# Four reorderings at the passages between the stages of a hybrid encoder layer on eight cores

## The chip, the cores and the metric

The kernel runs on all 8 cores of one Trainium2 chip, four to a die. Each core takes one half of one of the four sequences (batch 4, 8192 tokens of 1024 features) and computes the layer's output for its 4096 tokens; to do so it also reads the other half for the state space part. The cores do not talk to each other. The metric is the device time of the slowest core in microseconds, taken as the median of several executions.

A core has five engines with a program each: TensorE (PE, matrix products into PSUM), VectorE (DVE), ScalarE (ACT), GpSimd (POOL) and SyncE (SP). Here SP and GpSimd issue the transfers (DMA). Engines wait for each other by semaphores, and a waiting instruction holds up everything behind it on its own engine.

## What is computed

For a layer with RMS norms in front, the reference does this (shapes: D_SSM = D_NA = 512, 8 heads of 64):

```python
hn = rms_norm(h, norm_pre[i])
proj = hn @ w_in[i]
u_s, z_s, q, k, v, z_n = jnp.split(proj, splits, axis=-1)
y_s = s5_bidirectional(u_s, ...)                      # 32 groups x 16 channels, 64 complex states
y_s = jax.nn.gelu(y_s.astype(hn.dtype))
y_s = y_s * jax.nn.sigmoid(y_s @ w_glu[i] + b_glu[i])
y_s = y_s * jax.nn.silu(z_s)
y_n = neighborhood_attention_2d(q, k, v, na_rpb[i]) * jax.nn.silu(z_n)
mix = jnp.concatenate([y_s, y_n], axis=-1) @ w_out[i]
h = h + rms_norm(mix, norm_post[i])
e = rms_norm(p[i] @ w_ple[i], ple_norm[i])
h = h + jax.nn.sigmoid(h @ w_ple_gate[i]) * e
```

The attention looks from every token of a (128 x 64) grid at a window of 8 rows x 16 columns of neighbours.

## The kernel before

The program is written engine by engine: each stage has a function per engine (`pe_prog`, `dve_prog`, `act_prog`, `pool_prog`, `sp_prog`), and the order in these functions is the order on the engine. Nothing is reordered by a scheduler. `then_inc` counts a semaphore up when an instruction is done, `wait_ge` makes the engine wait for a count. A PSUM buffer is taken, filled and emptied in a fixed sequence (`Banks`: `wait_empty`, `filled`, `wait_full`, `emptied`, `wait_read`).

There are four stages.

**Stage u** (`block_u`, to about 264 us): 16 tiles s = 0..15 of 512 tokens, alternating between the other half of the sequence and the own half. TensorE makes the projections u and, for the own half, z. VectorE evicts them, scaled by the token's norm (`evict`, L442), in halves 0 and 1. SP stores u to `u_d` in eight transfers per tile (L282) and z to `zs_d`. The discretised matrices of the state space part are built on the way and stored to `mats_d`. At s = 15 VectorE also multiplies the tile `xb[0]`, the 512 tokens ahead of the own half (the halo), by its norms (L565), for the keys and values of these tokens.

**Stage m** (`block_m`, to about 692 us): 17 groups k = 0..16. Group k handles two of the 32 channel groups of the state space part and eight units of the projections k, v, q, z_n ("unit" n is one 128-column slice of a 512-token tile; units 0 to 7 are k and v of the halo, 8 to 15 k and v of tile 0, 16 to 19 its q, 20 to 23 its z_n, and so on). The weights are wk, wv, wq and wn; the last is the gate weight for z_n. Each is loaded by GpSimd and then scaled in place by VectorE with the gain of the norm (`weights`, L1080, eight instructions). For a group VectorE does, in this order: evictions of units 0 to 4 of the group, with `matrices` (L1126), `angles` and, in even groups, `normed` (L1115, the norm of the next x tile) between them; the masks `lag0` (L1209) 0 and 1; `twist` (L1163); a unit; masks 2 and 3; a unit; `scan`; a unit; `untwist`; `cosines` (L1151). TensorE's product T for mask 2 (L1053) goes into the buffer that mask 0 has to empty. VectorE evicts the v units into the buffer `Vs` (L1090); at group 1, unit 12, it first waits until the halo's values in `Vs` are stored to `v_d` (L807).

**Stage a** (`block_a`, to about 855 us): attention in 144 items, by scores (PE L1459), exponential (ACT L1433), multiplication with the bias table (DVE L1520) and weighted sum (PE L1490). The bias table lies in four pieces in the x buffers; the last piece is loaded by GpSimd (L846) at the end of stage m and its exponential is taken at items 8 to 11 (ACT L1424). `M.last_stores` is the last y, q and z_n store of stage m. `scaled` (L1542) writes the finished attention output to `mixn`.

**Stage t** (`block_t`, the tail): 32 output tiles t of 128 tokens, with a lead: the GLU products of the state space part (L1765) run LEAD = 5 steps ahead, t = -5 to -1. Per step TensorE computes `out` (16 products; kt < 4 with the attention half `mixn`, kt >= 4 with the state space half `mixs`, L1742), `ple` (4 products, the embedding part, L1754), the GLU product five steps on, and the gate two steps back (L1775). ScalarE squares and sums `out` and `ple`, GpSimd makes the root (L1664), VectorE makes h (L1801), and the next step's `out` waits for h, because it uses the same PSUM buffer. VectorE makes the mixing tiles with L1817, L1820 and L1825; `out` of the first four tiles needs four of them.

## Time and profile before

| | us |
|---|---|
| median of 3 executions | 1168.93 |
| lowest, highest | 1167.21, 1216.22 |
| profiled execution | 1169.75 |
| its span, slowest core (core 4) | 1168.2 |
| spans of cores 0 to 7 | 1149.3, 1159.9, 1152.2, 1163.1, 1168.2, 1167.0, 1160.8, 1153.0 |
| busy on core 4: TensorE, VectorE, ScalarE, GpSimd | 992.2, 869.3, 641.2, 178.5 |
| from 300 to 345: TensorE, VectorE, DMA share | 35.4, 34.4, 0.52 |
| from 780 to 900 in two windows, TensorE | 39.1 of 50, 49.1 of 70 |

The span is the time from the first to the last instruction of a core. The profile is of one execution; its time is 0.8 us over the median. A busy TensorE is not one at its peak, since products are pipelined and the clock it is granted changes between 1.2 and 2.4 GHz (shown as 0.50 and 1.00). The busy shares are averages over stages that have different limits.

### The profile page before, as it was taken

To read this page: it belongs to the slowest core of one execution; us is meant where nothing else is said; L and a number is where in the kernel's file an instruction comes from. 1 tells how busy PE (TensorE), PEld (TensorE's weight loads), DVE (VectorE), ACT (ScalarE), POOL (GpSimd) and SP (SyncE) were. 2 spreads that over 40 slices of the span, in tenths; PEclk is the share of its full clock that TensorE was granted. 3 is DMA by queue.
4 is the path that set the end of the run, shared out by engine and by line. 5 is a ranking of instruction groups with operands and counts; after the bars stand their busy time and mean duration, and the time that the engine had idled before them with its cause. 6 is when DMAs were issued, how large, how long until landed. Compare 5 with 4: busy or idle time off the path is not lost.

```text
span 1168.2 us, 21148 instructions; the slowest of 8 cores (1149.3 to 1168.2 us)
## 1 busy us (share of the span) xinstructions
PE 992.2 (85%) x6388; PEld 494.9 (42%) x6480; DVE 869.3 (74%) x1360; ACT 641.2 (55%) x1022; POOL 178.5 (15%) x236
## 2 busy tenths in 40 slices
PE   4788957997699898898988977777768999999995
PEld 1333423444355454454644534434423444444442
DVE  0386938995787887878878636878857999999973
ACT  2336332433344554445556559999866666665642
POOL 2000000012000000000000000000002554555554
PEclk9889979998899999999999997989969999999998
DMA  9978995897824435344344396977474787677663
GB/s 128 217 144 153 170 198 124 192 212 165 157 91 118 127 102 168 110 118 115 103 138 143 81 248 233 230 214 194 93 170 110 171 181 172 165 190 187 140 158 108
DMA packets 119774, 182.22 MB, mean 156 GB/s; under 512 B 51952, under 2 KB 88816, under 8 KB 115696
## 3 DMA queue, kind: packets, MB, share of 16 engines
q1 hardware_dynamic: 111088, 136.43, 40.4%
q0 software_dynamic: 8576, 44.44, 24.4%
q8 instruction: 55, 0.90, 0.3%
q14 instruction: 55, 0.45, 0.2%
HBM read 153.69 MB, written 61.08 MB: 184 GB/s over the span
## 4 chain that ended last, share of the span: by engine, by line
PE 40%; DVE 29%; DMA 12%; issue 11%; ACT 5%; DVEq 1%; SPq 1%; POOL 1%; POOLq 0%; ACTq 0%
PE ps L1742 9%; PE ps L1775 9%; PE ps L968 6%; PE ps L1490 4%; DMA u_d<-sb_ust 3%; PE ps L1459 3%; DMA sb_cst<-cst 3%; PE ps L1754 2%; ACT sb_E L1433 2%; DVE sb_R L1177 2%; DVE sb_tt L1163 2%; DVE sb_ust L442 2%; PE ps L1765 2%; DVE sb_m L418 2%; DVE sb_MM L1126 2%
## 5 line engine op out<-in xcount | busy, mean ns | idle before, releaser
L407 PE MATMUL ps<-sb_x,sb_wu 128*128 128x512 bf16 x468 | 110.9, 393 | 19.1 <-DVE sb_ust L442 16.4
L1775 PE MATMUL ps<-sb_wgate,sb_h1T 128*128 128x512 bf16 x504 | 117.0, 383 | 4.9 <-ACT sb_sg L1717 4.4
L1433 ACT ACTIVATE sb_E<-ps 128x1024 bf16<-128x1024 f32 (+5 forms) x144 | 107.1, 809 | 3.5 <-PE ps L1459 3.2
L1520 DVE TENSOR_TENSOR sb_E<-sb_E,sb_x 128x1024 bf16<-128x1024 bf16 (+3 forms) x128 | 71.2, 594 | 39.8 <-ACT sb_E L1433 39.3
L1669 POOL TENSOR_TENSOR sb_et<-sb_et,sb_h 128x1024 f32<-128x1024 f32 x32 | 75.5, 2358 | 65.0 <-DVE sb_h L1805 57.1
L1459 PE MATMUL ps<-sb_Qb,sb_Kb 64*128 64x256 bf16 (+3 forms) x544 | 51.9, 264 | 38.4 <-ACT sb_E L1433 34.9
L1490 PE MATMUL ps<-sb_E,sb_Vb 128*64 128x256 bf16 (+4 forms) x1088 | 80.8, 268 | 2.1 <-DVE sb_E L1520 0.9
L407 PEld LDWEIGHTS ps<-sb_x,sb_wu 128*128 128x128 bf16 x480 | 48.1, 101 | 80.1 <-issue 27.7
L1775 PEld LDWEIGHTS ps<-sb_wgate,sb_h1T 128*128 128x128 bf16 x512 | 50.4, 99 | 66.5 <-issue 7.6
L1712 ACT ACTIVATE sb_h1b<-sb_h 128x1024 bf16<-128x1024 f32 x32 | 33.8, 1057 | 79.8 <-DVE sb_h L1805 79.8
L1742 PE MATMUL ps<-sb_wout,sb_mixn 128*128 128x512 bf16 x250 | 67.1, 387 | 9.5 <-DVE sb_h L1801 4.8
L968 PE MATMUL ps<-sb_x,sb_wk 128*128 128x512 bf16 x279 | 67.6, 385 | 4.9 <-DVE sb_Vs L1090 2.6
L407 PE MATMUL ps<-sb_x,sb_wz 128*128 128x512 bf16 x252 | 61.4, 400 | 11.1 <-DVE sb_ust L442 10.6
L966 PE MATMUL ps<-sb_wv,sb_x 128*128 128x512 bf16 x271 | 67.2, 386 | 0.8
L1742 PE MATMUL ps<-sb_wout,sb_x 128*128 128x512 bf16 x250 | 66.0, 386 | 0.5 <-issue 0.2
L968 PE MATMUL ps<-sb_x,sb_wn 128*128 128x512 bf16 x241 | 64.6, 411 | 0.8
L1490 PEld LDWEIGHTS ps<-sb_E,sb_Vb 128*64 128x64 bf16 x1088 | 48.3, 116 | 29.1 <-issue 27.2
L364 ACT ACTIVATE sb_sq<-sb_x 128x2048 bf16<-128x2048 bf16 x32 | 59.2, 1898 | 1.2 <-DMA sb_x<-xs 1.2
L968 PE MATMUL ps<-sb_x,sb_wq 128*128 128x512 bf16 x248 | 58.4, 379 | 1.5 <-DVE sb_Vs L1090 1.0
L1817 DVE SCALAR_TENSOR_TENSOR sb_x<-sb_tzs,sb_x 128x512 bf16<-128x512 bf16 x32 | 53.5, 1671 | 5.8 <-ACT sb_tzs L1697 5.8
L1801 DVE SCALAR_TENSOR_TENSOR sb_h<-ps,sb_rr,sb_npost 128x1024 f32<-128x1024 f32 x32 | 41.0, 1280 | 21.2 <-POOL sb_rr L1664 21.2
L932 ACT ACTIVATE sb_Ts<-ps 128x384 bf16<-128x384 f32 x64 | 29.3, 485 | 44.5 <-PE ps L1054 44.5
(201 smaller groups left out, 2025.7 us busy)
## 6 DMA issues: line engine op xcount, KB each, us to landing
sb_xo<-xo SPq DMA_DIRECT2D x32, 512.0 KB, 5.5
out<-sb_et SPq DMA_DIRECT2D x32, 512.0 KB, 5.7
sb_x<-xs POOLq DMA_DIRECT2D x15, 1024.0 KB, 14.0
sb_x<-xn POOLq DMA_DIRECT2D x9, 1024.0 KB, 12.1
u_d<-sb_ust SPq DMA_DIRECT2D x128, 64.0 KB, 8.7
sb_Ub<-u_d SPq DMA_DIRECT2D x32, 256.0 KB, 4.4
v_d<-sb_Vs SPq DMA_DIRECT2D x9, 768.0 KB, 6.7
sb_Vb<-v_d SPq DMA_DIRECT2D x9, 768.0 KB, 8.9
```

What stands on the lines that cost most here:

```text
L364: q.activation(out=sq[s % 2][:, 4 * h:4 * h + 4, :], in_=xb[s % NX][:, 4 * h:4 * h + 4, :], func=AF.Square).then_inc(s_sq, 1)
L407: ins = q.matmul(B.pair(k)[:, (ct % 2) * 512:(ct % 2) * 512 + 512], lhsT=w[:, kt, ct * 128:(ct + 1) * 128], rhs=x[:, kt, :], start=(kt == ...
L966: ins = q.matmul(B.f32(k), lhsT=x[:, kt, cs], rhs=wv[:, kt, :], start=(kt == 0), stop=(kt == 7))
L968: ins = q.matmul(B.f32(k), lhsT=W[nm][:, kt, cs], rhs=x[:, kt, :], start=(kt == 0), stop=(kt == 7))
L1433: B.emptied(k, q.activation(out=E[n % NE][:, 0:2 * m].rearrange("p (h m) -> p h m", h=2), in_=B.pair(k).rearrange("p (h m) -> p h m", h=2) ...
L1459: ins = q.matmul(B.pair(k)[:, 512 * h + kb * nq:512 * h + kb * nq + nq], lhsT=Kb[(i + kb) % 3][rows, hp, 128 * s:128 * s + 128], rhs=rhs, ...
L1490: ins = q.matmul(ps[rows, o0:o0 + c7], lhsT=lhsT, rhs=E[n % NE][:, x0:x0 + c7], start=(n % 4 == 0 and kb == 0), stop=(n % 4 == 3 and kb == ...
L1520: q.tensor_tensor(out=ev, in0=ev, in1=tv, op=ALU.mult).then_inc(s_prob, 1)
L1669: q.tensor_tensor(out=et[u % NO][:], in0=et[u % NO][:], in1=h1[u % NH][:], op=ALU.add).then_inc(s["fin"], 1)
L1742: ins = q.matmul(B.pair(k)[:, 512 * h:512 * h + 512], lhsT=lhsT, rhs=X.wout[:, (kt + 4) % 8, 512 * h:512 * h + 512], start=(kt == 0), stop ...
L1775: ins = q.matmul(B.pair(k)[:, 512 * h:512 * h + 512], lhsT=h1T[t % 2][:, kt, :], rhs=X.wgate[:, kt, 512 * h:512 * h + 512], start=(kt == 0 ...
L1817: q.scalar_tensor_tensor(out=z, in0=tz[n % 2][:], scalar=1.0, in1=z, op0=ALU.add, op1=ALU.mult).then_inc(s["yz"], 1)
```

## The change

The same work is done, in another order, at four places.

1. Passage from stage u to stage m. At s = 15 the halo's normalisation stands behind the eviction of u's half 1; `matrices(1)` stands behind `cosines(0)`, past both z evictions.
2. Start of stage m. GpSimd waits for the halo's value store (`d_v`) between the loads of wq and wn, and with wn everything behind it in GpSimd's program waits. VectorE scales wq in group 1 behind mask 3 instead of ahead of mask 0, and wn at the start of group 2.
3. Passage from stage m to stage a. SP issues the last stores before the loads of z_n for i = 1 and q for i = 2.
4. Start of the tail. wple is loaded at m = 7 of stage a instead of m = 33. TensorE waits for the whole of `mixn`, for wout and wple, then computes ple(0) and the attention half of out(0), then the GLU lead; out(0) at t = 0 has only its state space half left.

```diff
@@ stage u, VectorE
-                if s == 15:
-                    e.wait_ge(s_halo, 15)
-                    P.d_x[0].wait(e, 3)
-                    for h in range(2):
-                        ...
                 if s in d_chunk:
                     bchunk(d_chunk[s])
...
                 evict("u", s, 1)
+                if s == 15:
+                    e.wait_ge(s_halo, 15)
+                    P.d_x[0].wait(e, 3)
+                    for h in range(2):
+                        ...
                 ahead(e, q, s)
@@ stage m, GpSimd
             d_w["q"].start(q.dma_start(out=wq[:], in_=dr["wq"]))
+            d_v.wait(e, 0)
             d_w["n"].start(q.dma_start(out=wn[:], in_=dr["wn"]))
@@ stage m, VectorE
-                if s == 15:
-                    matrices(1)
...
             cosines(0)
+            matrices(1)
             for k in range(17):
+                if k == 2:
+                    weights("n", wn, P.npre)
                 for i in range(5):
                     unit(8 * k + i)
...
-                if k == 1:
-                    weights("q", wq, npre8)
-                    weights("n", wn, P.npre)
                 if k < 16:
                     lag0(k, 0)
                     lag0(k, 1)
...
                 if k < 16:
                     lag0(k, 2)
                     lag0(k, 3)
+                if k == 1:
+                    weights("q", wq, npre8)
                 unit(8 * k + 6)
@@ stage a, SP
+            M.last_stores(e, q)
             loadz(q, 1)
             loadq(q, 2)
-            M.last_stores(e, q)
             M.stored(e)
@@ stage a, GpSimd
+                if m == 7:
+                    X.d["wple"].start(q.dma_start(out=X.wple[:], in_=dr["wple"]))
...
-                elif m >= 9 and m % 2 and g == 12:
-                    X.d["wple"].start(q.dma_start(out=X.wple[:], in_=dr["wple"]))
@@ tail, TensorE (out and ple are the loops of before as functions)
             e.wait_ge(A.s_nz, 36)
             e.wait_ge(A.s_ln, 71)
+            X.d["wout"].wait(e, 3)
+            e.wait_ge(A.s_mix, 36)
+            ple(0)
+            B.wait_empty(e, ("out", 0))
+            for h in range(2):
+                out(0, h, range(4))
             for t in range(-LEAD, 34):
-                if t == 0:
-                    e.wait_ge(A.s_mix, 36)
                 if 0 <= t < 32:
...
+                        ins = out(t, h, range(8) if t else range(4, 8))
                     B.filled(k, ins)
...
+                if 1 <= t < 32:
+                    ple(t)
```

The program's order shows the second place so. On VectorE, the rows from the eviction of unit 12 (`sb_Vs`, the first row) in group 1, before:

```order
L1090 CAST sb_Vs<-ps 128x4x2x64
L1080 TENSOR_SCALAR sb_wq<-sb_wq,sb_npre 128x512 x8
L1080 TENSOR_SCALAR sb_wn<-sb_wn,sb_npre 128x512 x8
L1209 TENSOR_TENSOR sb_tm<-ps,sb_cst 128x128
L1213 SCALAR_TENSOR_TENSOR sb_tm<-sb_cst,sb_tm 128x128
L1209 TENSOR_TENSOR sb_tm<-ps,sb_cst 128x128
L1213 SCALAR_TENSOR_TENSOR sb_tm<-sb_cst,sb_tm 128x128
L1163 TENSOR_TENSOR sb_tt<-ps,sb_rt 128x384 x4
L1090 CAST sb_Vs<-ps 128x4x2x64
L1209 TENSOR_TENSOR sb_tm<-ps,sb_cst 128x128
L1216 TENSOR_TENSOR sb_Ts<-sb_tm 128x128
L1209 TENSOR_TENSOR sb_tm<-ps,sb_cst 128x128
```

and now:

```order
L1089 CAST sb_Vs<-ps 128x4x2x64
L1208 TENSOR_TENSOR sb_tm<-ps,sb_cst 128x128
L1212 SCALAR_TENSOR_TENSOR sb_tm<-sb_cst,sb_tm 128x128
L1208 TENSOR_TENSOR sb_tm<-ps,sb_cst 128x128
L1212 SCALAR_TENSOR_TENSOR sb_tm<-sb_cst,sb_tm 128x128
L1162 TENSOR_TENSOR sb_tt<-ps,sb_rt 128x384 x4
L1089 CAST sb_Vs<-ps 128x4x2x64
L1208 TENSOR_TENSOR sb_tm<-ps,sb_cst 128x128
L1215 TENSOR_TENSOR sb_Ts<-sb_tm 128x128
L1208 TENSOR_TENSOR sb_tm<-ps,sb_cst 128x128
L1215 TENSOR_TENSOR sb_Ts<-sb_tm 128x128
L1079 TENSOR_SCALAR sb_wq<-sb_wq,sb_npre 128x512 x8
```

The two scalings are gone from in front of the first mask (`sb_tm`); that of wq stands behind the fourth mask. The end of VectorE's group 1 and the start of group 2 now read:

```order
L1186 TENSOR_TENSOR sb_tt<-sb_R,sb_rt 128x256 x4
L1193 TENSOR_TENSOR sb_Hs<-sb_tt 128x256
L1195 TENSOR_TENSOR sb_Hs<-sb_tt 128x256
L1150 TENSOR_SCALAR sb_rt<-sb_yb 128x384
L1079 TENSOR_SCALAR sb_wn<-sb_wn,sb_npre 128x512 x8
L1125 TENSOR_TENSOR sb_MM<-sb_cst,sb_sc 128x512 x4
L1137 TENSOR_SCALAR sb_yn<-sb_cst,sb_fr 128x256
```

The scaling of wn stands between the cosines (`sb_rt`) and the matrices (`sb_MM`) of the next group.

On SP, from the last load for items ahead of the stage to the first load of the next round, before:

```order
L1365 DMA sb_Kb<-k_d 128x2048
L1368 DMA sb_Vb<-v_d 128x3072
L1374 DMA sb_Zb<-zn_d 128x2048
L1371 DMA sb_Qb<-q_d 128x2048
L794 DMA y_d<-sb_ysb 128x512 x2
L810 DMA q_d<-sb_Qg 128x2048
L811 DMA zn_d<-sb_zg 128x2048
L810 DMA q_d<-sb_Qg 128x2048
L811 DMA zn_d<-sb_zg 128x2048
L1365 DMA sb_Kb<-k_d 128x2048
L1371 DMA sb_Qb<-q_d 128x2048
```

and now:

```order
L1366 DMA sb_Kb<-k_d 128x2048
L1369 DMA sb_Vb<-v_d 128x3072
L794 DMA y_d<-sb_ysb 128x512 x2
L810 DMA q_d<-sb_Qg 128x2048
L811 DMA zn_d<-sb_zg 128x2048
L810 DMA q_d<-sb_Qg 128x2048
L811 DMA zn_d<-sb_zg 128x2048
L1375 DMA sb_Zb<-zn_d 128x2048
L1372 DMA sb_Qb<-q_d 128x2048
L1366 DMA sb_Kb<-k_d 128x2048
L1372 DMA sb_Qb<-q_d 128x2048
```

The third `sb_Zb` and `sb_Qb` loads moved behind the six stores; nothing else did.

On TensorE, the start of the tail, behind the last weighted sum, before:

```order
L1493 MATMUL ps<-sb_E,sb_Vb 64x32
L1765 MATMUL ps<-sb_x,sb_wglu 128x512 x20
L1742 MATMUL ps<-sb_wout,sb_mixn 128x512 x4
L1742 MATMUL ps<-sb_wout,sb_x 128x512 x4
L1742 MATMUL ps<-sb_wout,sb_mixn 128x512 x4
L1742 MATMUL ps<-sb_wout,sb_x 128x512 x4
L1754 MATMUL ps<-sb_wple,sb_pT 128x512 x4
L1765 MATMUL ps<-sb_x,sb_wglu 128x512 x4
```

and now:

```order
L1494 MATMUL ps<-sb_E,sb_Vb 64x32
L1745 MATMUL ps<-sb_wple,sb_pT 128x512 x4
L1732 MATMUL ps<-sb_wout,sb_mixn 128x512 x8
L1778 MATMUL ps<-sb_x,sb_wglu 128x512 x20
L1732 MATMUL ps<-sb_wout,sb_x 128x512 x8
L1778 MATMUL ps<-sb_x,sb_wglu 128x512 x4
L1732 MATMUL ps<-sb_wout,sb_mixn 128x512 x4
L1732 MATMUL ps<-sb_wout,sb_x 128x512 x4
```

Twelve products stand in front of the 20 of the GLU lead, and eight are left of tile 0 behind it.

## Rows read from the trace of the kernel before

**Rows 1.** The page, the chain that ended last, share of the span.

```profile
PE 40%; DVE 29%; DMA 12%; issue 11%; ACT 5%; DVEq 1%; SPq 1%; POOL 1%; POOLq 0%; ACTq 0%
```

**Rows 2.** Timeline of VectorE, 262 to 344: start, duration, instruction, [idle before it, releaser].

```profile
262.39 1.22 DVE L442 TENSOR_TENSOR sb_ust<-ps,sb_rs 128x1024 bf16<-128x1024 f32 x1
...
313.43 0.69 DVE L1090 CAST sb_Vs<-ps 128x512 bf16<-128x512 f32 x1 [5.69 <-DMA v_d<-sb_Vs]
...
316.14 2.19 DVE L1080 TENSOR_SCALAR sb_wn<-sb_wn,sb_npre 128x512 bf16<-128x512 bf16 x8
318.24 0.28 DVE L1209 TENSOR_TENSOR sb_tm<-ps,sb_cst 128x128 f32<-128x128 f32 x1
...
333.02 0.35 DVE L1151 TENSOR_SCALAR sb_rt<-sb_yb 128x384 f32<-128x384 f32 x1
...
343.42 0.29 DVE L1209 TENSOR_TENSOR sb_tm<-ps,sb_cst 128x128 f32<-128x128 f32 x1 [0.41 <-DVE sb_zg L1102]
```

**Rows 3.** DMA issues, 285 to 302: transfer, queue, size, us to landing.

```profile
sb_wq<-wq POOLq DMA_DIRECT2D x1, 1024.0 KB, 11.9
sb_wn<-wn POOLq DMA_DIRECT2D x1, 1024.0 KB, 18.4
sb_x<-xn POOLq DMA_DIRECT2D x1, 1024.0 KB, 19.6
v_d<-sb_Vs SPq DMA_DIRECT2D x1, 768.0 KB, 13.3
```

**Rows 4.** DMA issues, 334 to 342.

```profile
v_d<-sb_Vs SPq DMA_DIRECT2D x1, 768.0 KB, 6.2
```

**Rows 5.** Timeline of TensorE, 264 to 345.

```profile
268.64 0.91 PE L1031 MATMUL ps<-sb_MM,sb_mt 128*128 128x512 bf16 x2 [4.02 <-DVE sb_zst L442]
269.34 3.30 PE L968 MATMUL ps<-sb_x,sb_wk 128*128 128x512 bf16 x8
...
282.57 1.03 PE L984 MATMUL ps<-sb_Ub,sb_Bs 128*64 128x256 bf16 x4 [3.42 <-DMA sb_Ub<-u_d]
...
329.95 1.89 PE L968 MATMUL ps<-sb_x,sb_wq 128*128 128x512 bf16 x8
...
336.67 1.67 PE L968 MATMUL ps<-sb_x,sb_wn 128*128 128x512 bf16 x7
...
343.86 0.22 PE L1053 MATMUL ps<-sb_Cs,sb_mt 128*128 128x128 bf16 x1 [0.69 <-DVE sb_tm L1209]
```

**Rows 6.** Timeline of ScalarE, 309.

```profile
309.40 0.85 ACT L932 ACTIVATE sb_Ts<-ps 128x384 bf16<-128x384 f32 x2
```

**Rows 7.** Timeline of ScalarE, 702.

```profile
702.72 0.95 ACT L1424 ACTIVATE sb_x<-sb_x 128x896 bf16<-128x896 bf16 x1 [3.64 <-DMA sb_x<-tab]
```

**Rows 8.** Windows: PE, PEld, DVE, ACT, POOL busy (x), clock, DMA share, GB/s.

```profile
704.00:710.00 6.00, 4.44 (x64) 2.77 (x64) 2.72 (x8) 5.70 (x12) 0.00 (x0) 0.50 1.01 402
```

**Rows 9.** Timeline of SP's queue, 263.

```profile
263.84 5.19 SPq L282 DMA_DIRECT2D u_d<-sb_ust  x8
```

**Rows 10.** Timeline of TensorE at the start of the tail, 857 to 879.

```profile
857.94 5.77 PE L1765 MATMUL ps<-sb_x,sb_wglu 128*128 128x512 bf16 x15 [5.30 <-ACT sb_x L1680]
...
869.79 1.87 PE L1742 MATMUL ps<-sb_wout,sb_mixn 128*128 128x512 bf16 x4 [3.90 <-DVE sb_x L1825]
...
873.05 1.03 PE L1742 MATMUL ps<-sb_wout,sb_mixn 128*128 128x512 bf16 x4
...
874.78 1.03 PE L1754 MATMUL ps<-sb_wple,sb_pT 128*128 128x512 bf16 x4
...
878.76 1.02 PE L1742 MATMUL ps<-sb_wout,sb_mixn 128*128 128x512 bf16 x4 [2.09 <-DVE sb_h L1801]
```

**Rows 11.** Timeline of ScalarE, 859.

```profile
859.14 0.63 ACT L1680 ACTIVATE sb_x<-sb_x 128x512 bf16<-128x512 bf16 x1 [1.72 <-DMA sb_x<-y_d]
```

**Rows 12.** Timeline of VectorE, 853 and 862.

```profile
853.38 1.26 DVE L1542 TENSOR_TENSOR sb_mixn<-sb_nz,sb_rd 128x256 bf16<-128x256 f32 x2
...
862.05 0.69 DVE L1825 SCALAR_TENSOR_TENSOR sb_x<-sb_th,sb_x 128x512 bf16<-128x512 bf16 x1
```

More of the change, by code:

```diff
@@ L559, in dve_prog @@
                                         op0=ALU.mult).then_inc(P.s_wk, 1)
-                if s == 15:
-                    e.wait_ge(s_halo, 15)
-                    P.d_x[0].wait(e, 3)
-                    for h in range(2):
-                        xs = xb[0][:, 4 * h:4 * h + 4, :]
-                        q.tensor_tensor(out=xs, in0=xs, in1=P.rsn[:, 0, :].unsqueeze(1).broadcast_to([128, 4, 512]),
-                                        op=ALU.mult).then_inc(P.s_hn, 1)
                 if s in d_chunk:
@@ L576, in dve_prog @@
                 evict("u", s, 1)
+                if s == 15:
+                    e.wait_ge(s_halo, 15)
+                    P.d_x[0].wait(e, 3)
+                    for h in range(2):
+                        xs = xb[0][:, 4 * h:4 * h + 4, :]
+                        q.tensor_tensor(out=xs, in0=xs, in1=P.rsn[:, 0, :].unsqueeze(1).broadcast_to([128, 4, 512]),
+                                        op=ALU.mult).then_inc(P.s_hn, 1)
                 ahead(e, q, s)
@@ L1722, in pe_prog, with out, ple @@
             e = c.pe.on(q)
+            def out(t, h, kts):
+                j, qr = t // 4, t % 4
+                for kt in kts:
+                    if kt < 4:
+                        lhsT = X.mixn[:, kt, 512 * j + 128 * qr:512 * j + 128 * qr + 128]
+                    else:
+                        lhsT = mixs[j % 2][:, kt - 4, 128 * qr:128 * qr + 128]
+                    ins = q.matmul(B.pair(("out", t))[:, 512 * h:512 * h + 512], lhsT=lhsT,
+                                   rhs=X.wout[:, (kt + 4) % 8, 512 * h:512 * h + 512], start=(kt == 0), stop=(kt == 7))
+                return ins
+            def ple(t):
+                k = ("ple", t)
+                X.d["wple"].wait(e, 0)
+                X.d["pT"].wait(e, 3)
+                B.wait_empty(e, k)
+                if t >= 1:
+                    e.wait_ge(s["e"], t)
+                for h in range(2):
+                    for kt in range(2):
+                        ins = q.matmul(B.pair(k)[:, 512 * h:512 * h + 512], lhsT=X.pT[:, kt, 128 * t:128 * t + 128],
+                                       rhs=X.wple[:, kt, 512 * h:512 * h + 512], start=(kt == 0), stop=(kt == 1))
+                B.filled(k, ins)
             e.wait_ge(A.s_nz, 36)
             e.wait_ge(A.s_ln, 71)
+            X.d["wout"].wait(e, 3)
+            e.wait_ge(A.s_mix, 36)
+            ple(0)
+            B.wait_empty(e, ("out", 0))
+            for h in range(2):
+                out(0, h, range(4))
             for t in range(-LEAD, 34):
-                if t == 0:
-                    e.wait_ge(A.s_mix, 36)
                 if 0 <= t < 32:
-                    j, qr = t // 4, t % 4
+                    j = t // 4
                     k = ("out", t)
-                    X.d["wout"].wait(e, 3)
                     e.wait_ge(s["mix"], 4 * j + 4)
```

19 lines of the change are left out of this document (removed).

## The prediction

> **What bounds the kernel now.** I read the views in the order of their width. The chain of waits comes first [rows 1]: 40% of the span is TensorE, 29% VectorE, 12% DMA. No engine is the limit of all stages; a moved instruction is worth what the wait at its own place is worth. Core 4 sets the span, 1168.2 us, and all numbers below are of that core. Second, for each of the four places that the diff touches, the timelines of the engines that wait there.
>
> *Place one, groups k=1 and k=2 of the middle stage.* VectorE evicts V unit 12 at 313.43 after 5.69 us of idleness, put down to the value store v_d [rows 2]. That store was issued at 300.0 and took 13.3 us [rows 3]; with no GpSimd load in flight a later one took 6.2 us [rows 4]. In flight with the slow one were wn (286.0+18.4 = 304.4) and the next x tile (293.6+19.6 = 313.2) [rows 3]: the store landed, at 313.3, with the second of them. Behind the eviction stands the scaling of wq and wn, 2.19 us for wn and as much for wq, which has the same shape [rows 2], and only then the small masks (L1209) for which TensorE waits.
>
> *Place two, the end of the first stage.* TensorE waits 4.02 us for the z evictions, and then 3.42 us more for the tile Ub [rows 5].
>
> *Place three, the start of attention.* ScalarE waits 3.64 us for the last table piece [rows 7].
>
> *Place four, the start of the tail.* TensorE starts the first GLU product at 857.94 at the low clock, stands still 3.90 us until VectorE has made the fourth mixing tile, and then runs 16 products of tile 0 until 874.78, half of them at the low clock; the next tile starts at 878.76, when VectorE has its h [rows 10].
>
> **The change part by part.**
>
> *wn behind the value store.* GpSimd now issues wn, and behind it in its program the x tile, only once v_d has landed. Nothing of GpSimd's is in flight at 300.0, since wq landed at 285.5+11.9 = 297.4 [rows 3]. The store then takes between 6.2 [rows 4] and 13.3 us [rows 3]; I take 6.2, since its conditions are nearest: landed at 306.3. VectorE is free at 307.7 (313.43 less 5.69, [rows 2]), so its wait goes whole. What is late next is ScalarE: the masks need its evictions, which run from 309.40, the first of the two done near 309.9 [rows 6]. So the first mask moves from 318.24 to 309.9, 8.3 us.
>
> *Scaling of wq and wn moved.* Both still run, wq behind the fourth mask of k=1, wn at the start of k=2. VectorE works without a real gap from 318.24 to the first mask of k=2 at 343.42, 25.2 us [rows 2]. Now twice 2.19 = 4.4 us of scaling lie inside this stretch: 309.9+25.2+4.4 = 339.5. **The gain at that point is 3.9 us, not 8.3.** TensorE needs wq for the q units, the second of which started at 329.95 [rows 5]; VectorE now scales wq ahead of the scan, about halfway between 309.9 and the end of k=1 at 327.2 (below), some 9 us earlier than TensorE asked for it, so no loss lies there. TensorE needs wn at unit 20; VectorE's scaling ends near 329.4. From there TensorE is 7.3 us ahead of its old start of that unit (336.67), while the mask comes only 3.9 us earlier: its old stall of 0.69 [rows 5] becomes about 4.
>
> *The clock.* Where TensorE had stood still for 4.02 us, the next eight products took 3.30 us against 1.89 for such a group at 329.95 [rows 5]: 1.4 us more, at the 1.2 GHz level of the clock instead of 2.4. The new stall is of the same length. The price lies between 0 (VectorE has the next masks to make meanwhile) and 1.4; I take 0.6. **Place one: 3.9-0.6 = 3.3 us**, with 2.5 and 3.9 as bounds.
>
> *Does wn come in time?* Issued at 306.9, it takes 11.9 (wq, first in its queue) to 18.4 us (wn, behind wq) [rows 3]: landed between 318.8 and 325.3. VectorE reaches the scaling when it has made the cosines: 333.02+0.3 [rows 2] less 8.3 plus wq's 2.2, that is 327.2. The cover is 1.9 us at the worst. The x tile behind wn is read five groups later. SP's loads for k=2 now run beside wn and x and may land as late as they, at 325. From the second q unit at 329.95 to the stall at 343.2 TensorE has 13.2 us of work [rows 5]; 325.4+13.2 = 338.6 is still ahead of the mask at 339.5, so that costs nothing.
>
> *Last states evicted first.* The halo's normalisation moves behind the eviction of u at s=15, and the building of matrices(1) behind both z evictions. TensorE's 4.02 us stall shrinks. What is late next is Ub, at 282.57, whatever was done before [rows 5]; its chain starts with SP's eight u_d stores at 263.84, directly behind other loads that it had to issue first, while the eviction ended at 262.39+1.22 = 263.6 [rows 2, 9]. An earlier eviction thus releases nothing. I take 0; the upper bound is the 3.42 us wait, and a loss is excluded, since the halo tile is later only inside the same wait.
>
> *Last stores ahead of two loads.* SP issues y, q and zn stores before Zb(1) and Qb(2). These two are read 20 us later or more. For the table piece to land sooner the queue would have to run dry, but the DMA engines are busy 1.01 of the time even from 704 to 710, after it landed [rows 8]. I take 0; bounds 0 and 3.64. The Trainium skill, DMA: Bandwidth & Descriptors, Queues, rings and completion order, says that an engine takes turns between its queue rows packet by packet; by that rule the order inside SP's row leaves GpSimd's share alone, and the term would be exactly 0 where the wait's row alone allows 3.64.
>
> *The tail's lead.* New in front of the five GLU products: four ple products of tile 0 and its eight products of the attention half. They start when the last scaled tile is there, 853.38+1.26 = 854.6 [rows 12]. Eight at the low clock took 3.26 us (869.79 to 873.05) [rows 10], so twelve take 4.9: the GLU lead starts at 859.5 to 859.8 instead of 857.94. Is that covered? ScalarE waited for the y tile until 859.14 [rows 11], and VectorE used the first GLU result only at 862.05 [rows 12]. A product at 859.8 gives that result by 861.3 and ScalarE's 0.7 us ends at 862: just in time even at the low clock. The chain of five mixing tiles on VectorE keeps its pace, so tile 0's second half starts at 869.8 as before, or up to 0.6 earlier, since wple no longer competes with the y tile. It has 8 products instead of 16 and no ple in between; after nearly 4 us of idleness all 8 run at 1.2 GHz: 3.26 us instead of 4.99 (869.79 to 874.78), 1.7 us. With half of the 0.6 added, **place four: 2.0 us**. Bounds: 0.5 (if the emptier TensorE is at the low clock for tile 1 too, 1.7 us of the same kind) and 3.5. The wple load itself moves into the middle of attention, where nothing waits for it.
>
> **The sum.** 3.3+0+0+2.0 = 5.3 us from the profiled execution's 1169.75: 1164.4. This execution lies 0.8 us over the median of the three runs, 1168.93. Prediction: **1163.6**.
>
> **The rivals.**
> 1. *wn comes late, place one gives nothing.* A wait for wn takes the place of the wait for v_d. It would need a landing at 327.2+3.3 = 330.5, 23.6 us after the issue; the longest in the rows is 19.6 [rows 3]. For it speaks that wn and x now meet all of SP's loads. Time: 1168.9-2.0 = 1166.9. Chance 0.10.
> 2. *wn comes so late that the kernel is slower.* The scaling of wn stands at the head of VectorE's k=2, before matrices, halo and eviction, so every microsecond beyond 327.2 goes through whole. From a landing at 332.5 on (3.3+2.0 us late) both gains are gone; at 338 the time is 1168.9+5.5 = 1174.4. What could do it is the issue side: GpSimd now writes wn's and x's descriptors while VectorE is at work without a gap, as it was when x was issued at 293.6. The 19.6 us of x are the nearest row and lie 6 short of the 25.6 needed. Chance 0.05. The Trainium skill, SBUF — State Buffer, SBUF: two separate sides, states such a rule: a VectorE instruction in a two-port mode locks GpSimd out, and its descriptors wait.
> 3. *The store isn't held up by the GpSimd loads.* Then it lands at 313 as before, wn is issued only at 313.9 and lands 326 to 332; 4.4 us of scaling moved later is all that happens, and place one ends between 0 and a small loss. Time 1166.9 to 1168.9. Against it: the 6.2 us [rows 4]. Chance 0.08.
> 4. *The two places priced at 0 pay.* If Ub's chain or the table moves, 3.4 and 3.6 us at most: 1163.6-7.0 = 1156.6 to 1161. For it: on some cores SP may be ahead of the eviction, and one profile shows one order of arrival. Chance 0.22.
>
> The forecast itself (1161 to 1166) has 0.50; what is left, 0.05, is anything else. The range 1156 to 1168.8 leaves out rival 2, and about half of what is beyond the upper end of 4 and of the unnamed. A measurement of this kernel can tell 2%, 23 us, from no change; none of the cases reaches that far. Faster 0.02, same 0.96, slower 0.02.
>
> **What would show it.** Value store in about 6 us; no VectorE idleness before V unit 12; first mask of k=1 some 8 us and of k=2 some 4 us earlier, relative to that store's issue; a TensorE stall of about 4 us before it; Ub's wait grown to 5 or 6 us; the table's wait unchanged; GLU lead begun with 12 products before it, tile 0's second half in 3.3 us, tile 1 about 2 us earlier relative to the end of attention. I am wrong if wn's scaling waits for its load, if the store still takes over 10 us, or if the stall in k=2 drags the following groups.

## The result, and the profile after

The changed kernel takes 1165.26 us in the median of 18 runs (1159.94 to 1228.76), the kernel before 1168.88 us in 18 runs of the same series. The ratio of the two is 0.9969, with a 95% interval from 0.9954 to 0.9984: 3.6 us less, between 1.9 and 5.4. Some runs of most kernels (here those of 1216.31 and 1228.76 us) have one die at a lower granted clock and are left out of the ratios, which are therefore not exactly the quotients of two medians. Predicted were 1163.6 us, 5.3 less than before, in a range from 1156.0 to 1168.8.

The profiled execution is 1165.32 us long. Its slowest core is now core 7 and no longer core 4; this list of the cores (span, mean granted clock of TensorE) is why no single pair of cores can be compared over the whole program:

```profile
core 4: 1154.4 us, clock 0.949
...
core 6: 1144.4 us, clock 0.951
core 7: 1163.8 us, clock 0.943
```

Nineteen us lie between cores 6 and 7 of one execution. They arise mostly before the places of this change: the scaling of wv by VectorE, the last step that both kernels have at the same place, begins between 236.3 and 249.9 us after the start. So I cut the timeline of VectorE on each core into stretches and take means over the eight cores. The stretches are: from the scaling of wv (line `weights("v", ...)`) to the first mask of k=0 (A); to the first mask of k=1 (B); to that of k=2 (C); from the end of the last product of `mixn`, which ends attention, to h of tile 0 (D); and to h of tile 2 (E). The means over the eight cores, in us:

| kernel | A | B | C | D | E | ratio to before, 95% interval |
|---|---|---|---|---|---|---|
| before | 35.5 | 29.6 | 25.2 | 22.4 | 16.0 | |
| changed | 36.1 | 22.2 | 29.7 | 20.6 | 17.9 | 0.9969 (0.9954 to 0.9984) |

What lies between C and D (masks of k=2 to the end of attention, some 511 us) differs by 0.6 us in the means and moves by more than that from profile to profile (509.6 to 512.2 over all kernels here); the last 231.0 us, from h of tile 4 to that of tile 31, are 0.4 shorter.

**Place one** is seen in VectorE's timeline on core 4 (columns: start us, duration us, engine, line, operation, operands, count; in brackets the idle time before it and what ended it). It answers to [rows 2]:

```profile
299.88 0.69 DVE L1089 CAST sb_Vs<-ps 128x512 bf16<-128x512 f32 x1
302.20 0.29 DVE L1208 TENSOR_TENSOR sb_tm<-ps,sb_cst 128x128 f32<-128x128 f32 x1 [1.63 <-ACT sb_Ts L933]
...
308.76 2.19 DVE L1079 TENSOR_SCALAR sb_wq<-sb_wq,sb_npre 128x512 bf16<-128x512 bf16 x8
...
319.70 2.18 DVE L1079 TENSOR_SCALAR sb_wn<-sb_wn,sb_npre 128x512 bf16<-128x512 bf16 x8
...
331.93 0.29 DVE L1208 TENSOR_TENSOR sb_tm<-ps,sb_cst 128x128 f32<-128x128 f32 x1 [0.41 <-DVE sb_zg L1101]
```

The 5.69 us in front of V unit 12 are gone. The mask behind it waits 1.63 us for ScalarE's eviction, which the prediction named as late next. Both scalings run without a wait. From mask to mask it is 331.93-302.20 = 29.7 us. The DMA issues of the same core from 286 to 300 us (KB, us to landing) answer to [rows 3]:

```profile
sb_wn<-wn POOLq DMA_DIRECT2D x1, 1024.0 KB, 9.5
sb_x<-xn POOLq DMA_DIRECT2D x1, 1024.0 KB, 16.7
v_d<-sb_Vs SPq DMA_DIRECT2D x1, 768.0 KB, 5.1
sb_mt<-mats_d SPq DMA_DIRECT2D x1, 256.0 KB, 17.6
```

The store takes 5.1 us, on all cores 3.2 to 6.7, mean 4.4; before it took 7.5 to 14.3, mean 12.4. What now pays is SP's load of `mt` for k=2, with 17.6 us beside wn and x: TensorE waits for it, and runs the first q products at the low clock, as its timeline shows. With the 1.23 us that it waits for the first mask at 332.36, this is the stall of about 4 us that the prediction had in one piece. The mask at 331.93 is not moved by it:

```profile
315.77 0.61 PE L1032 MATMUL ps<-sb_MM,sb_mt 128*128 128x512 bf16 x2 [2.68 <-DMA sb_mt<-mats_d]
316.22 3.51 PE L969 MATMUL ps<-sb_x,sb_wq 128*128 128x512 bf16 x8
```

**From u to m** TensorE's timeline on core 4 has one long stall in place of the two of [rows 5], and the Ub products behind it are slow:

```profile
266.98 1.89 PE L967 MATMUL ps<-sb_wv,sb_x 128*128 128x512 bf16 x8
274.08 1.03 PE L985 MATMUL ps<-sb_Ub,sb_Bs 128*64 128x256 bf16 x4 [5.21 <-DMA sb_Ub<-u_d]
274.91 0.63 PE L988 MATMUL ps<-sb_Ub,sb_Bs 128*64 128x128 bf16 x4
```

On core 7, the slowest, the same wait lies on the chain that ended last. Of that chain (start us, us, what) the pieces around it are:

```profile
261.87 0.47 SPq L781
...
262.49 0.36 SPq L282
...
266.74 0.42 SPq L282
...
267.20 9.92 DMA u_d<-sb_ust
...
277.61 3.56 DMA sb_Ub<-u_d
...
281.41 1.03 PE ps L985 x4
```

VectorE had evicted that u at 259.3. SP issued loads until 262.3, then its eight stores until 267.2, and the last took 9.9 us to land.

**The tail** on core 4 answers to [rows 10]. Attention ends at 840.98+1.26 = 842.2:

```profile
842.70 1.86 PE L1745 MATMUL ps<-sb_wple,sb_pT 128*128 128x512 bf16 x4 [2.45 <-DVE sb_mixn L1543]
844.36 2.40 PE L1732 MATMUL ps<-sb_wout,sb_mixn 128*128 128x512 bf16 x8
846.60 2.98 PE L1778 MATMUL ps<-sb_x,sb_wglu 128*128 128x512 bf16 x12
...
856.57 3.57 PE L1732 MATMUL ps<-sb_wout,sb_x 128*128 128x512 bf16 x8 [3.15 <-DVE sb_x L1838]
...
863.96 1.02 PE L1732 MATMUL ps<-sb_wout,sb_mixn 128*128 128x512 bf16 x4 [2.11 <-DVE sb_h L1814]
...
871.73 1.02 PE L1732 MATMUL ps<-sb_wout,sb_mixn 128*128 128x512 bf16 x4 [2.42 <-DVE sb_h L1814]
872.59 1.81 PE L1732 MATMUL ps<-sb_wout,sb_x 128*128 128x512 bf16 x4
```

Tile 1 starts 21.7 us behind the end of attention, where it was 878.76-854.64 = 24.1. Tile 2, at 871.73, drops to the low clock.

### The profile page after: what moved, and what is told of

Same layout as the page of the kernel before. It is cut to its first block, busy times and chain, and to the rows that moved or that the text cites. A ratio compares the mean times of both kernels' runs of the same rounds, so it can differ in the third digit from the quotient of the medians.

```text
span 1163.8 us, 21241 instructions; the slowest of 8 cores (1144.4 to 1163.8 us)
## 1 busy us (share of the span) xinstructions
PE 1001.1 (86%) x6480; PEld 496.0 (43%) x6480; DVE 870.8 (75%) x1360; ACT 641.2 (55%) x1022; POOL 177.6 (15%) x236
## 3 DMA queue, kind: packets, MB, share of 16 engines
q0 software_dynamic: 8576, 44.44, 23.7%
## 4 chain that ended last, share of the span: by engine, by line
DVE 35%; PE 33%; issue 12%; DMA 10%; ACT 5%; DVEq 2%; SPq 1%; POOL 1%; POOLq 0%; ACTq 0%
PE ps L1732 7%; PE ps L1788 6%; PE ps L969 5%; PE ps L1491 4%; PE ps L1460 3%; DMA u_d<-sb_ust 3%; DMA sb_cst<-cst 3%; DVE sb_R L1176 2%; DVE sb_tt L1162 2%; DVE sb_MM L1125 2%; ACT sb_E L1434 2%; DVE sb_ust L442 2%; PE ps L1745 2%; DVE sb_x L1830 2%; DVE sb_m L418 2%
## 5 line engine op out<-in xcount | busy, mean ns | idle before, releaser
L407 PE MATMUL ps<-sb_x,sb_wu 128*128 128x512 bf16 x480 | 114.5, 399 | 18.6 <-DVE sb_ust L442 14.1
L1460 PE MATMUL ps<-sb_Qb,sb_Kb 64*128 64x256 bf16 (+3 forms) x544 | 52.3, 265 | 39.6 <-ACT sb_E L1434 36.1
L969 PE MATMUL ps<-sb_x,sb_wn 128*128 128x512 bf16 x256 | 70.4, 427 | 1.3 <-DVE sb_wn L1079 1.3
L1732 PE MATMUL ps<-sb_wout,sb_x 128*128 128x512 bf16 x256 | 68.4, 392 | 2.7 <-DVE sb_x L1838 2.7
L407 PE MATMUL ps<-sb_x,sb_wz 128*128 128x512 bf16 x256 | 58.9, 387 | 8.3 <-DVE sb_ust L442 8.3
L1491 PEld LDWEIGHTS ps<-sb_E,sb_Vb 128*64 128x64 bf16 x1088 | 48.4, 116 | 29.4 <-issue 27.6
```

Source lines behind the costliest of these rows:

```text
L407: ins = q.matmul(B.pair(k)[:, (ct % 2) * 512:(ct % 2) * 512 + 512], lhsT=w[:, kt, ct * 128:(ct + 1) * 128], rhs=x[:, kt, :], start=(kt == ...
L969: ins = q.matmul(B.f32(k), lhsT=W[nm][:, kt, cs], rhs=x[:, kt, :], start=(kt == 0), stop=(kt == 7))
L1460: ins = q.matmul(B.pair(k)[:, 512 * h + kb * nq:512 * h + kb * nq + nq], lhsT=Kb[(i + kb) % 3][rows, hp, 128 * s:128 * s + 128], rhs=rhs, ...
L1491: ins = q.matmul(ps[rows, o0:o0 + c7], lhsT=lhsT, rhs=E[n % NE][:, x0:x0 + c7], start=(n % 4 == 0 and kb == 0), stop=(n % 4 == 3 and kb == ...
L1732: ins = q.matmul(B.pair(("out", t))[:, 512 * h:512 * h + 512], lhsT=lhsT, rhs=X.wout[:, (kt + 4) % 8, 512 * h:512 * h + 512], start=(kt == ...
```

## The experiments

All ratios are to the kernel before, measured beside each kernel. Its own median moved from series to series (1168.9, 1166.3, 1164.4, 1167.1), and the intervals are 4 to 7.5 us wide, so an edit worth 2 or 3 us is read in the stretches and only the larger ones in the time. The stretches of one profile vary too where nothing was edited. B+C is 54.8, 54.4, 53.4 and 54.2 us in the four kernels with place one as before (before, a2, a3, b4), mean 54.2. D is 22.4, 22.4, 22.0, 21.3 and 22.0 in the five with the tail as before (before, a1, b1, b2, a3), mean 22.0, and E is 15.6 to 16.7 there, mean 16.2. The profile of before lies at the upper end of the first two.

| kernel | A | B | C | D | E | ratio to before, 95% interval |
|---|---|---|---|---|---|---|
| a1 place one | 33.6 | 22.2 | 29.9 | 22.4 | 16.5 | 1.0002 (0.9981 to 1.0023) |
| b1 scalings alone | 34.8 | 23.2 | 29.7 | 22.0 | 15.6 | 1.0001 (0.9972 to 1.0030) |
| b2 wait alone | 34.6 | 28.9 | 25.2 | 21.3 | 16.7 | 0.9989 (0.9967 to 1.0010) |
| a3 u to m | 36.8 | 28.2 | 25.2 | 22.0 | 16.3 | 1.0001 (0.9981 to 1.0021) |
| a2 tail | 35.6 | 29.2 | 25.2 | 20.9 | 17.9 | 0.9998 (0.9979 to 1.0017) |
| b4 wple alone | 35.6 | 29.0 | 25.2 | 21.1 | 16.3 | one execution: 1164.65, before 1165.47 |
| b3 changed, GLU first | 35.5 | 22.2 | 29.7 | 18.0 | 17.1 | 0.9978 (0.9952 to 1.0005) |
| a4 changed, x late | 29.3 | 22.3 | 30.8 | 20.9 | 17.6 | 0.9941 (0.9919 to 0.9962) |
| c1 changed, x at k=1 | 29.8 | 22.2 | 29.9 | 20.7 | 17.2 | 0.9921 (0.9893 to 0.9949) |
| c2 c1 and b3 together | 28.6 | 22.2 | 30.2 | 18.0 | 16.5 | 0.9889 (0.9857 to 0.9921) |
| c4 c2, old order u to m | 32.2 | 22.2 | 29.8 | 18.0 | 17.1 | 0.9918 (0.9890 to 0.9945) |
| c5 c2 and filling products | 29.4 | 22.2 | 29.9 | 18.0 | 14.9 | 0.9875 (0.9845 to 0.9906) |

### Place one: whole, and in its two halves

a1 makes the two edits of place one in the kernel before, b2 only the wait, b1 only the scalings:

```diff
             d_w["q"].start(q.dma_start(out=wq[:], in_=dr["wq"]))
+            d_v.wait(e, 0)                        # a1, b2
             d_w["n"].start(q.dma_start(out=wn[:], in_=dr["wn"]))
...
+                if k == 2:                        # a1, b1
+                    weights("n", wn, P.npre)
...
-                if k == 1:                        # a1, b1
-                    weights("q", wq, npre8)
-                    weights("n", wn, P.npre)
...
+                if k == 1:                        # a1, b1
+                    weights("q", wq, npre8)
```

> The kernel before with the first place alone: wn behind the value store, wq scaled behind the fourth mask of k=1, wn at the start of k=2. Theory A (place one carries the whole gain): 3.3 us as in the prediction's sum, so 1165.3 to 1165.9 against a before of about 1168.9; the first masks of k=0 and k=1 stand 22 us apart on every core (29.6 in the mean of before), those of k=1 and k=2 29.8 (25.2). Rival B (the gain comes from all places in small parts): 1 to 2 us.

> The kernel before with the two scalings moved (wq behind the fourth mask of k=1, wn to the start of k=2) and no wait for the value store: wn is issued at once, as before. The prediction's mechanism: the store still takes about 13 us beside wn and x, VectorE still waits for it; the first masks of k=0 and k=1 stand 29.6-4.4 = 25.2 us apart, those of k=1 and k=2 29.8: 55.0 us in all against 54.8, the kernel unchanged. The prediction's rival 3 (the store does not need the wait; the moved scalings do the work): 52 us for the two stretches as in the changed kernel.

> The kernel before with the wait alone: wn behind the value store, both scalings where they were, at the end of k=1's first half. The prediction's mechanism: the store lands in 5 to 7 us, VectorE evicts V unit 12 early, scales wq, and then has to wait for wn, which is issued only then and takes 8 to 12 us more; the masks of k=1 come 29 to 31 us after those of k=0, the masks of k=2 25.2 us later: 54 to 56 us in all, the kernel unchanged to 1 us slower. Rival (the scaling of wn does not wait, since its load is fast in the emptier queues): 26.6 and 25.2, 51.8 us, as good as the changed kernel.

The stretches of a1 are those of the changed kernel: B+C is 52.1 us against 54.8, a gain of 2.7, or of 2.1 against the mean of the four. Its time shows no gain; the interval reaches down to -2.2 us. I take the stretches, since B is 22.2 or 22.3 us on every core of every kernel with these edits, but an end-to-end gain of place one alone is not shown.

With the wait alone the store lands in 3.2 to 5.3 us, and VectorE then waits for wn on every core, 2.2 to 6.5 us. Of core 4 the timeline of VectorE has:

```profile
305.49 2.19 DVE L1081 TENSOR_SCALAR sb_wn<-sb_wn,sb_npre 128x512 bf16<-128x512 bf16 x8 [4.21 <-DMA sb_wn<-wn]
```

B+C is 54.1, inside the 53.4 to 54.8 of the kernels without any edit here: this half gives nothing that can be seen, as expected.

The scalings alone leave 53.0, 1.8 less than before, where I expected no gain. VectorE still waits for the store, 2.0 to 3.9 us on all cores, but the store took 9.6 to 11.5 us in this profile and not 13. Of core 4, VectorE's timeline:

```profile
295.01 0.69 DVE L1090 CAST sb_Vs<-ps 128x512 bf16<-128x512 f32 x1 [2.01 <-DMA v_d<-sb_Vs]
```

The shorter wait is the whole of that gain. Wherever VectorE waits for the store, B is 24.8 us plus the wait in before, a2, a3 and b4 (core 4 of before: 24.8+5.7 = 30.5), and 20.6 plus the wait in b1 (core 4: 20.6+2.0 = 22.6), to 0.02 us on each of these cores. The 4.2 us between the two come back in C. At the same wait the scalings alone gain nothing, and both edits together gain the wait less 2.0 us. The wait is 4.8 us in the mean of before and 4.4, 3.4 and 4.2 in a2, a3 and b4, where the store takes 12.0, 11.0 and 11.8 us, with 7.3 to 14.2 on single cores. What decides within this range was not found.

### From u to m

a3 makes the edits of that passage alone: the halo's normalisation behind `evict("u", 15, 1)`, and `matrices(1)` behind `cosines(0)`.

> The kernel before with the passage u to m alone: last u state evicted ahead of the halo's normalisation, matrices(1) behind both z evictions. The prediction's term was 0. Theory A: 0 within 0.8 us; the stall for zst goes to 0.5 and the one for Ub grows to 5 or 6 us, since the last u_d stores still leave behind SP's matrix loads and run beside GpSimd's 1 MB x load. Rival B: the later halo and matrices cost something, first mask of k=0 0.5 to 1 us later after the scaling of wv (36.1 us in the mean of after, 35.5 of before), the kernel 0.5 to 1 us slower.

The time is unchanged within its interval, which excludes neither theory. The expected shift of stalls is there: 0.5 us for zst, and 3.6 to 8.2 us for Ub. Stretch A can be cut at the first Ub product. Over the six kernels with the old order and the load of x as before (before, a1, a2, b1, b2, b4) it starts 30.5 us behind the scaling of wv in the mean, over the three with the new order (changed, a3, b3) 30.6. So the earlier eviction releases nothing. But from there to the first mask it takes 4.5 us with the old order and 5.5 with the new one, as rival B had it. The clock makes the difference. This piece is 3.6 us where the granted clock is 1.00 throughout, on 25 of the 48 cores with the old order and on 1 of the 24 with the new one; on all others it is 4.9 to 6.1 us at a mean granted clock of 0.51 to 0.72. Core 4 of a1 shows the other level of what is shown above for the changed kernel, behind a shorter wait:

```profile
275.31 0.60 PE L985 MATMUL ps<-sb_Ub,sb_Bs 128*64 128x256 bf16 x4 [1.99 <-DMA sb_Ub<-u_d]
275.75 0.39 PE L988 MATMUL ps<-sb_Ub,sb_Bs 128*64 128x128 bf16 x4
```

Four products in 0.60 us there and in 1.03 us here are the 2.4 and the 1.2 GHz level. The old order split TensorE's idleness into 4.0 us for zst and up to 5.7 for Ub, with some 10 us of work in between; the new one makes one piece of it, and the products behind it pay 1 us. In a3 alone this is hidden, since B is shorter by as much: the wait for the store in it is 3.4 us and not 4.8; in the changed kernel, where VectorE no longer waits for the store in B, nothing hides it.

### The store behind a large load, once more

The last u_d stores are slow too, 7.6 to 9.9 us each on core 7, and beside them as well a load of 1 MB by GpSimd is in flight: the x tile of s=15, issued at 262.5 us on core 7 and landed 13.4 us later. That tile is first read at k=4. a4 moves it behind wn:

```diff
             for s in range(16):
...
-                if L < 16:
+                if s == 15:
+                    pass
+                elif L < 16:
...
             d_w["n"].start(q.dma_start(out=wn[:], in_=dr["wn"]))
+            P.d_x[19 % NX].start(q.dma_start(out=xb[19 % NX][:], in_=dr["xn"][3]))
```

> The changed kernel, and GpSimd's last x load of the first stage (tile xn 3, first read at k=4) is moved behind wn. Theory A (a small store behind a 1 MB GpSimd load in flight takes 8 us instead of 5, as v_d did at place one): the last u_d stores land in 5 us or less instead of 8.3, Ub is there 3 us or more earlier, TensorE's wait for it shrinks from 5 or 6 us to 2 or 3, and the kernel gains 2.5 to 4 us on the changed one (about 1162). Rival C (the stores are slow for themselves: 64 KB in 512-byte rows, eight behind another): the stores stay at 7 to 8 us and the time at 1165.

The stores' issues from 258 to 262 us, core 5 of a4:

```profile
u_d<-sb_ust SPq DMA_DIRECT2D x7, 64.0 KB, 2.3
sb_Cs<-mats_d SPq DMA_DIRECT2D x2, 64.0 KB, 3.5
```

And from 264 to 266 us, core 7 of the changed kernel:

```profile
u_d<-sb_ust SPq DMA_DIRECT2D x3, 64.0 KB, 8.3
```

2.3 us instead of 8.3; over all cores of a4 the last eight take 2.0 to 3.5 us. TensorE no longer waits for Ub, but for 0.5 us on one core; its timeline on core 5 runs through:

```profile
268.74 1.89 PE L970 MATMUL ps<-sb_wv,sb_x 128*128 128x512 bf16 x8
270.56 0.62 PE L988 MATMUL ps<-sb_Ub,sb_Bs 128*64 128x256 bf16 x4
```

Stretch A is 28.5 us on six cores and 29.3 in the mean, nearly 7 less than in the changed kernel, more than the 2.5 to 4 that I expected: the whole wait goes, and the low clock behind it. The ratio, 0.9941, lies below that of the changed kernel by 3.3 us, with intervals that just overlap. Rival C falls. C has grown from 29.7 to 30.8, up to 32.5 on core 7, where TensorE waits 6.0 us for `Cs`. c1 therefore loads this tile at k=1, in the place of the next one, and that one at k=2.

> The changed kernel with xn tile 3 loaded at k=1 and the next tile at k=2, so no 1 MB load runs beside the last u_d stores, and wn has the queues to itself. Theory A: scaling of wv to the first mask of k=0 28.5 us (changed kernel 36.1), masks of k=1 to those of k=2 back at 29.8 us (30.8, up to 32.5, with the tile directly behind wn, where TensorE waited 4 to 6 us for mats_d), so 8 us less than the changed kernel, 1 us less than a4. Rival E (the gain of a4 came from somewhere else than the stores): 36 us and no gain.

C is back at 29.9, with one core of eight at 31.1. A is 28.5 on five cores and 29.2, 32.6 and 34.0 on the others, where TensorE waits for earlier evictions or `mt` and not for Ub. The ratio is 0.9921, 5.6 us below that of the changed kernel, with intervals that don't overlap.

### The tail

a2 is the tail's part of the change alone, b4 only its load of wple at m=7. b3 is the changed kernel with the twelve products behind the five GLU products:

```diff
-            ple(0)
-            B.wait_empty(e, ("out", 0))
-            for h in range(2):
-                out(0, h, range(4))
             for t in range(-LEAD, 34):
+                if t == 0:
+                    ple(0)
+                    B.wait_empty(e, ("out", 0))
+                    for h in range(2):
+                        out(0, h, range(4))
```

> The kernel before with the tail alone: twelve products ahead of the GLU lead, wple loaded at m=7. Theory A: the half a product group saved at tile 0 (1.7 us earlier h of tile 0) is given back, because tiles 1 and 2 both run at the 1.2 GHz level, 9.1 and 9.2 us from h to h where before one of them took 7.5; the time moves by 0 to -0.8 us. The prediction's own term was -2.0 us (then h of tile 2 comes 2 us earlier after the end of attention: 36.4 us instead of 38.4).

> The kernel before with wple loaded at m=7 instead of behind pT, the order of TensorE's tail untouched. Theory A (part of what the tail gained at tile 0 is the y tile, which no longer shares the queues with wple): ScalarE's wait of 1.7 us for the y tile shrinks, VectorE makes its first mixing product 3.9 to 4.5 us behind the end of attention instead of 5.75, h of tile 0 comes 20.5 to 21.5 us behind it instead of 22.4. Rival H (the y tile comes when it comes): 22.4 us in the mean of the cores, and VectorE's first at 5 to 6 us.

> The changed kernel with the twelve products behind the five GLU products of the lead instead of ahead of them, so that they fill TensorE's wait for the fourth mixing tile. Theory A (the lead's delay and the low clock ate the tail's gain): h of tile 0 comes 1.5 to 3 us earlier after the end of attention than in the changed kernel (20.6 us), since the mixing tiles start 1 us earlier and the second half of tile 0 runs at 2.4 GHz (8 products in 1.9 us, not 3.6); from h of tile 0 to that of tile 2 15 to 17 us instead of 17.9; the kernel gains 2 to 4 us on the changed one. Rival D (the stretch is bound by the clock whatever the order): 20.6 and 17.9, time unchanged.

The three take stretch D apart. In the kernel before, VectorE's first mixing product starts 5.1 us behind the end of attention in the mean, because ScalarE waits up to 2.4 us for the y tile on five cores [rows 11]. With wple loaded earlier that wait is gone and the product starts at 3.9 us on all eight cores. Core 4 of b4, to be held against 5.75 us before:

```profile
839.93 1.26 DVE L1542 TENSOR_TENSOR sb_mixn<-sb_nz,sb_rd 128x256 bf16<-128x256 f32 x2
845.11 0.69 DVE L1817 SCALAR_TENSOR_TENSOR sb_x<-sb_tzs,sb_x 128x512 bf16<-128x512 bf16 x1 [3.92 <-ACT sb_tzs L1697]
```

This load alone gives 22.4-21.1 = 1.3 us against the profile of before, but 0.9 against the mean of the five. Of that, 0.6 is the fourth mixing tile, done 13.6 us behind the end of attention on all cores of b4 and 13.9 to 14.5 in the means of the five. The rest is the clock at tile 0: D is 19.9 us on two cores of b4 and 21.3 to 21.5 on the six others. The twelve products ahead of the lead add 0.2 (a2) to 0.5 (changed) and no more. They shorten what follows the fourth mixing tile from 7.5 to 6.0 us, but that tile itself is done 14.6 us behind the end of attention instead of the 13.6 of b4, since GLU is late and VectorE waits for it. And E is 1.8 us longer. In the kernel before, 7.5 us lie between the h of two neighbouring tiles, and 9.2 where the products of the tile run at the low clock; that was one such tile or none per core. With the twelve products ahead it is both tiles on six cores of the changed kernel and one on the other two.

With GLU first, D is 18.0 us on every core: mixing at its full pace, the twelve products in TensorE's wait, the second half in 1.89 us. That is 2.6 less than the changed kernel; E is 17.1.

Theory A of a2 stands: D+E is 38.8 us, where the prediction's term needed 36.4. Of b3 the half on the stretches stands. The gain of 2 to 4 us in time on the changed kernel is not seen: its ratio, 0.9978, is not below 0.9969, and its interval, 0.9952 to 1.0005, is too wide to exclude it.

### Together, and the clock by itself

> The changed kernel with both corrections: xn tile 3 loaded at k=1 and the next tile at k=2, and the twelve products behind the GLU lead. The two places lie in different stages, so their stage times add: 28.5 us from the scaling of wv to the first mask of k=0, 22.2 and 29.8 between the masks, h of tile 0 18.0 us behind the end of attention and 15 to 18 us more to tile 2. Together 3.5 us less than c1 in the stages, 9 to 11 us less than the changed kernel; time 1152 to 1154 where the kernel before has 1164 to 1169. Rival: the slowest core's start and attention stretch hide part of it, 1155.

> As c2, but with the passage u to m in its order of before (halo normalised ahead of the last u state, matrices(1) between the z evictions). Theory A (the new order only merged two stalls of TensorE while Ub was late, and is worth its own stall once Ub is in time): TensorE waits 4 us for zst, and from the scaling of wv to the first mask of k=0 it takes 30 to 32 us instead of 28.5, the kernel 2 to 3 us slower than c2. Rival F (the order of that passage makes no difference in any case): 28.5 us and the time of c2.

c5 fills the waits in front of tiles 1 and 2 of the tail, in c2:

```diff
+                    if t in (1, 2):
+                        B.wait_empty(e, ("gate", 0))
+                        for i in range(12 if t == 1 else 10):
+                            q.matmul(B.pair(("gate", 0))[:, 0:512], lhsT=X.mixn[:, 0, 0:128],
+                                     rhs=X.wout[:, 4, 0:512], start=True, stop=True)
                     B.wait_empty(e, k)
```

> As c2, with 12 and 10 products without use (into the gate's bank, overwritten later) in TensorE's two waits of 2.9 and 2.4 us ahead of tiles 1 and 2 of the tail. Theory A (the idle time in front of a tile is what puts its first products at the 1.2 GHz level): tiles 1 and 2 run at 2.4 GHz on all cores, from h of tile 0 to h of tile 1 7.7 us and to h of tile 2 7.5 us more, 15.2 to 15.5 in all where the order without them takes 15 to 18.5 depending on the core; the time 1 to 2 us below c2. Rival G (the level falls whatever TensorE does there, or the products delay the tiles): 17 us or more, the time of c2 or above.

c2 takes 1153.5 us where before takes 1167.1, with a ratio of 0.9889; the stretches are those of its two parts, as expected. c4, which differs in the order from u to m alone, has a stretch A of 32.2 instead of 28.6 us, TensorE waiting 2.9 to 4.0 us for zst, and takes 1159.1 us. So the new order is worth 3.5 us in the stretch, but only once Ub is in time. The ratios lie 3.4 us apart and the medians 5.6, with intervals that overlap.

c5 has tiles 1 and 2 at the high level on all eight cores, 7.5 and 7.5 us, E 14.9. Of core 1, TensorE's timeline; L1772 are the products without use:

```profile
853.14 2.75 PE L1772 MATMUL ps<-sb_wout,sb_mixn 128*128 128x512 bf16 x12
856.25 1.02 PE L1738 MATMUL ps<-sb_wout,sb_mixn 128*128 128x512 bf16 x4 [0.36 <-DVE sb_h L1826]
...
861.43 2.32 PE L1772 MATMUL ps<-sb_wout,sb_mixn 128*128 128x512 bf16 x10
863.72 1.02 PE L1738 MATMUL ps<-sb_wout,sb_mixn 128*128 128x512 bf16 x4
```

The time, 1152.25 us, is 1.2 below c2 and inside its interval. The stretch settles it (theory A), the time doesn't contradict. It is the fastest kernel of this study, 1.25% below before.

## Why the prediction was right and wrong

The total was right: 5.3 us less were expected, 3.6 were measured, and 5.3 lies at the edge of the interval. Two of the terms behind it were not. They missed by 1 and 2 us in the same direction, and the measured time gained more than the stretches add up to (below), so that the total came this close is in part luck.

**Place one, 3.3 us: right, in its mechanism and nearly in size.** The store without wn and x in flight took 4.4 us in the mean, I had taken 6.2. The first mask of k=1 came 30.5-22.2 = 8.3 us earlier on core 4, the number of the prediction, because ScalarE bounds it then; in the mean of the cores it was 7.4. C grew by 4.5, where I had 4.4. On core 4 this leaves 3.7 us (3.9 were worked out), over all cores 2.9, since they had waited 4.8 us in the mean and core 4 5.7. Against the mean of the four kernels without these edits it is 2.2, below my lower bound of 2.5: one core of one profile had stood for all. wn landed in 9.5 us on core 4, less than the 11.9 to 18.4 that I had borrowed, so rivals 1 and 2 had no ground. VectorE worked without a gap meanwhile; of the lock that the Trainium skill, SBUF — State Buffer, SBUF: two separate sides, describes, no delay is seen in this load, which was issued 0.5 to 0.6 us after the store had landed, on all cores. Rival 3 is out: with the scalings alone the store takes 9.6 to 11.5 us, with the wait alone 3.2 to 5.3. The clock's price of 0.6 did not appear: from the masks of k=2 to those of k=3 it is 23.7 us in the mean of before and 23.6 in the changed kernel, though TensorE stalled.

**From u to m, 0: the step "a loss is excluded, since the halo tile is later only inside the same wait" failed.** Ub came when it came, as said, and the wait grew to 5.2 us on core 4, as said. But merging two stalls of TensorE costs 1 us by the clock. I had looked at who waits and not at what the longer idleness does to the products behind it, which I had priced at place one. I also read Ub's chain only up to SP's issue. The cause of the wait was the mechanism of place one, a small store beside a large load of GpSimd, and the trace of before had it: on core 4, seven of these stores with 9.5 us each beside an x load with 12.7. This is its line, from 264 to 268 us:

```profile
u_d<-sb_ust SPq DMA_DIRECT2D x7, 64.0 KB, 9.5
```

Correcting it takes nearly 7 us off the stretch and 3.3 (a4) to 5.6 us (c1) off the time, where the whole change brought 3.6.

**From m to a, 0: right.** The wait for the table is 3.4 to 5.1 us on the cores of before and 2.2 to 5.5 of the changed kernel, with a mean of 4.1 and 3.9. The Trainium skill, DMA: Bandwidth & Descriptors, Queues, rings and completion order, says that an engine takes turns between its queue rows packet by packet. I had concluded from it that an order inside SP's row leaves GpSimd's share alone; the trace agrees, with 0.1 us between the means.

**The tail, 2.0 us: the term was mis-sized, about 0 was measured.** Each part of it that the prediction named was there on core 4: tile 0's second half in 3.57 us (3.26), tile 1 2.4 us earlier (2.0). Three things were off. The earlier wple load gained about 0.9 us by b4, where half of 0.6 was in the sum. The lead was not "just in time": VectorE waited 0.86 us for its first result, and against b4 the chain of mixing tiles lost 1.0. And the case that I had put down as the lower bound, TensorE at the low clock for one more tile at 1.7 us, was the rule and not the exception: E grew by 1.9, and D had gained 1.7. (By its own terms that bound was 2.0-1.7 = 0.3 and not 0.5.)

Rival 4, that the places priced at 0 pay, had 0.22 and did not come; the price was on the other side. The sum of the changed stretches is 0.5-7.4+4.5-1.7+1.9 = -2.2 us, and -2.6 with the 0.4 at the end. This is inside the measured interval and 1 us short of its middle. With the means of the unedited kernels in place of the one profile of before it is 1.0-2.2-1.4+1.7-0.4 = -1.3 us (the 1.0 is the piece behind Ub), which is outside it. What makes up the rest is not settled.
